# Full-width weight tiles for some products of the larger experts in a two-block network kernel

## The chip, the cores and the metric

One core of one Trainium2 chip runs the whole program in one launch. The metric is the device time of a launch in microseconds. In the profile TensorE is PE (its weight loads are PEld), VectorE is DVE, ScalarE is ACT, GpSimd is POOL, and SyncE, which issues the DMAs, is SP.

## What is computed

Two blocks of a network over 256 tokens of width 1024, all in fp32: two layers (a mixer with a gated recurrence and differential attention, then a feed-forward net; a convolution mixer, then a mixture of experts), and after them two hybrid attention layers. What matters here is the mixture of experts. A router picks 2 of 8 experts for each token; each expert is a gated feed-forward net with a hidden width of 2816:

```python
def run_block(args):
    tok_idx, e = args
    xb = tokens[tok_idx]
    return (jax.nn.silu(xb @ w1[e]) * (xb @ w3[e])) @ w2[e]
```

Its rows are weighted with the gates and added back to the tokens that they came from.

## The kernel before, in words

All weights lie in one DRAM array, in the order of their use, cut into chunks of 16 blocks of 128 x 128 (1 MB). SP loads them into a ring of nine slots (`RING`), each as soon as the chunk that held its slot has been used up. An expert has 33 chunks: 22 of `w1` and `w3` (one for each tile of 128 hidden columns, `FT` = 22, with 2 x `KT` = 16 blocks) and 11 of `w2`.

The experts are ranked on the chip by their number of tokens, and each rank has a fixed capacity (`RANK_CAPS`, L42: 98, 88, 80, 72, 64, 64, 64; expert 0 has 64). `PLACES` (L45) sets the order: 64, 98, 64, 88, 80, 64, 72, 64 rows. An expert with 64 rows (`FEW`) has the tokens as the stationary operand and the weights as the moving one. The change leaves it alone. A larger one has the weights as the stationary operand and its n gathered tokens as the moving one, and goes through two functions:

- `hidden_tile` (L1704), called 22 times: for `w1` and `w3` (h) and for each of eight blocks of 128 inputs (kt) it multiplies. The 128 columns of a block are taken in two products of 64, one for each `side`: the left one writes PSUM partitions 0 to 63, the right one 64 to 127. The last product of a tile on each side tells `left_done` and `right_done`; ACT (L1934) and DVE (L2047) then make the hidden tile in `H`, and SP loads another chunk into the slot (L1679, L1680).
- `down` (L1715), called for each of 8 output tiles (o), sums over the 22 hidden tiles (m). Block number b = o * 22 + m lies in chunk b // 16. The last block of a chunk tells the sides' semaphores, and that of an output tile tells `y_left` and `y_right`. Between the output tiles PE turns the last result (`turn`, L1841) and adds it to its tokens (`place`, L1851).

```python
for c, side_done, _y, _g in sides:
    ins = pe.matmul(PS[c:c + 64, m % 4, h * T:h * T + n], w[:, h, kt, c:c + 64], src[:, kt, 0:n],
                    start=(kt == 0), stop=(kt == KT - 1))
```

An expert with 64 rows uses both widths already: `hidden_pair` (L1738) and `down_pair` (L1762) write one side each with 64 stationary columns, and between them stand the turns `turn_hidden` (L1748) and `spread_gates` (L1791) with 128. Other stages go through one helper line, L518, with operands of many widths.

Of the kernel before, what the change touches and what calls it, by code (L numbers as in the profile page):

```python
# [22 lines left out]
KT = D // P  # L23
T = 256
# [3 lines left out]
FT = FF // P  # L28
NE = 8
BLOCKS = 16  # L30
# [40 lines left out]
PRE_CH = MOD_CH + IN0_CH + OUT_CH + FFN_CH + MOD_CH + LAYERS * ADA_CH + PW1_CH + OUT_CH  # L71
STREAM_CH = PRE_CH + NE * EXPERT_CH + LAYERS * L2_CH
HOMES = (6144, 10752, 13104, 15968)

# [215 lines left out]
def build(nc, a):  # L292

    ctx = ExitStack()
    with ctx:
# [24 lines left out]
        PS = ctx.enter_context(nc.psum_tensor("PS", [P, 8, 512], F32))  # L320
# [20 lines left out]
        def area(at, n):  # L341
            return arena[:, at:at + n]

        landed = [ctx.enter_context(nc.semaphore(f"landed{i}")) for i in range(RING)]
        home_landed = [ctx.enter_context(nc.semaphore(f"home_landed{i}")) for i in range(len(HOMES))]
        ws = Stream(nc, ring, a["stream"], landed, [area(at, CH) for at in HOMES], home_landed, PRE_CH - OUT_CH + RING)
        late = ctx.enter_context(nc.semaphore("late_inputs"))
# [1134 lines left out]
        for m in range(KT):  # L1482
# [9 lines left out]
            stop = TAPS_BEFORE_GATE[m + 1] if m + 1 < KT else len(order)  # L1492
# [52 lines left out]
        H = area(0, FT * T).rearrange("p (k t) -> p k t", k=FT)  # L1545
# [18 lines left out]
        for t in range(2):  # L1564
            for kt in range(KT):
                steps.append(("pe!" if t + kt else "pe", lambda e, t=t, kt=kt: e.matmul(PS[:, 0, 8 * t:8 * t + 8], UX[:, kt, t * P:(t + 1) * P], ro[:, kt, :],
                                                                   start=(kt == 0), stop=(kt == KT - 1))))
# [85 lines left out]
        with Stage(nc, "experts", ["s1_built", "sg_built", "left_done", "right_done", "silu_ready", "hidden", "sg_turned", "pl_copied",  # L1653
# [49 lines left out]
            def _(pe):  # L1703
                def hidden_tile(e, m, src, n):  # L1704

                    w = ws.chunk(first + e * EXPERT_CH + m).rearrange("p (n k c) -> p n k c", n=2, k=KT)
                    for h in range(2):
                        for kt in range(KT):
                            for c, side_done, _y, _g in sides:
                                ins = pe.matmul(PS[c:c + 64, m % 4, h * T:h * T + n], w[:, h, kt, c:c + 64], src[:, kt, 0:n],  # L1710
                                                start=(kt == 0), stop=(kt == KT - 1))
                                if h == 1 and kt == KT - 1:
                                    ins.then_inc(side_done, 1)

                def down(e, o, n):  # L1715

                    for m in range(FT):
                        b = o * FT + m
                        g = first + e * EXPERT_CH + FT + b // BLOCKS
                        if b % BLOCKS == 0 or m == 0:  # L1720
                            ws.wait(pe, g)
                        if o == 0 and m >= FT - 3:
                            pe.wait_ge(hidden, e * FT + m + 1)
                        w = ws.chunk(g)[:, (b % BLOCKS) * P:(b % BLOCKS + 1) * P]
                        for c, side_done, y_done, _g in sides:
                            ins = pe.matmul(PS[c:c + 64, 4 + o % 2, 0:n], w[:, c:c + 64], H[:, m, 0:n],  # L1726
                                            start=(m == 0), stop=(m == FT - 1))
                            if m == FT - 1:
                                ins.then_inc(y_done, 1)
                            elif b % BLOCKS == BLOCKS - 1 and not FEW[e]:  # L1730
                                ins.then_inc(side_done, 1)
# [121 lines left out]
                def within_capacity():  # L1853
# [4 lines left out]
                    for e in range(NE):  # L1858
# [4 lines left out]
                        for m in range(FT):  # L1863
                            ws.wait(pe, first + e * EXPERT_CH + m)
                            if m >= 4:
                                pe.wait_ge(hidden, e * FT + m - 3)
                            elif e and m < 2:
                                pe.wait_ge(yc_copied, e * KT - 1 + m)
                            elif e:
                                pe.wait_ge(y_added, e * KT - 3 + m)  # L1870
                            hidden_tile(e, m, UCT, PLACES[e][1])
                            if m == 0 and e:
                                place_last(e - 1)
                            if m == 4:
                                spread_gates(e)
                        for o in range(KT):
                            if o >= 2:
                                pe.wait_ge(y_copied, turns_at[e] + o - 1)
                            else:
                                pe.wait_ge(hidden, e * FT + FT - 3)  # L1880
                            down(e, o, PLACES[e][1])
                            if o >= 1:
                                turn(e, o - 1)
                            if o >= 2:
                                place(e, o - 2)
                            if o == KT - 2 and e + 1 < NE:
                                pe.wait_ge(s1_built, 2 * e + 4)
                                gather(e + 1, 0)
# [7 lines left out]
                def over():  # L1896

                    for e in range(NE):
                        for m in range(FT):
                            ws.wait(pe, first + e * EXPERT_CH + m)  # L1900
                            if e * FT + m >= 4:
                                pe.wait_ge(hidden, e * FT + m - 3)
                            hidden_tile(e, m, UX, T)
                        pe.wait_ge(gd_built, e + 1)
                        if e:
                            pe.wait_ge(gb_copied, e)
                        for t in range(2):
                            ins = pe.matmul(PS[:, 6, t * P:(t + 1) * P], ones, GD[:, t, :], start=True, stop=True)
                        ins.then_inc(gate_spread, 1)
                        pe.wait_ge(hidden, e * FT + FT - 3)  # L1910
                        for o in range(KT):
                            if e * KT + o >= 2:
                                pe.wait_ge(weighted, e * KT + o - 1)
                            down(e, o, T)
# [894 lines left out]
```

## Time and profile before

| | |
|---|---|
| median of the runs shown | 2013.85 us (2008.72, 2013.85, 2016.44) |
| profiled execution, its own time | 2011.3 us |
| its span | 2009.5 us |
| PE busy | 1806.1 us, 90%, 18202 matmuls |
| PE weight loads | 1474.0 us, 73%, 18202 |
| DVE, ACT, POOL busy | 825.6, 391.2, 2.3 us |
| mean granted TensorE clock | 0.945 of full |
| read from HBM | 476 MB, 238 GB/s over the span |

The span is that from the first to the last instruction. A matmul's busy time runs from its start to its modelled end, so that matmuls in a row overlap, and a group's busy time is that of their union. "128*64 128x98" is a matmul with 128 rows and 64 columns of weights, whose moving operand has 98 columns (here: 98 tokens). Idle time of an engine is named after what ended it; "issue" is idle time for which the profile shows no releaser. The experts' stage lasts from about 783 to 1486 us.

### The profile page before, as it was taken

The numbers are of one execution on the slowest core, as the hardware profiler recorded it, in microseconds if no ns is written. First come the engines' busy times: TensorE is split into PE (matmuls) and PEld (weight loads), VectorE is DVE, ScalarE is ACT, GpSimd is POOL, SyncE is SP. The second block draws the span as 40 slices with busy tenths as digits, with TensorE's granted clock in tenths as the row PEclk, the third lists the DMA queues.
The fourth block names the chain that finished last, engine by engine and source line by source line (L and its number), as shares of the span: only waits on it lengthen the run. The fifth ranks groups of instructions, "written<-read, shape, count | busy, mean of one in ns | idle before, by whom it ended". The sixth has DMA issues, their size and how long they took to land. (4 is left out here: it accounts for less than half of the span.)

```text
span 2009.5 us, 43104 instructions
## 1 busy us (share of the span) xinstructions
PE 1806.1 (90%) x18202; PEld 1474.0 (73%) x18202; DVE 825.6 (41%) x2248; ACT 391.2 (19%) x1107; POOL 2.3 (0%) x6
## 2 busy tenths in 40 slices
PE   6999897999989887999988989978969998899987
PEld 4686666888868765789687887777658876688766
DVE  3756562778958812111110101011123766227651
ACT  3332333000014232000000000000021233112331
POOL 0000000000000000000000000000000000000000
PEclk8999998999999886999999999999989988899988
DMA  9622332899973222999999999999983412234100
GB/s 391 242 106 89 121 143 88 313 359 354 382 287 126 98 112 106 398 417 345 388 419 390 326 368 354 421 418 370 377 367 126 168 64 84 84 126 168 43 1 21
DMA packets 67909, 480.22 MB, mean 239 GB/s; under 512 B 7424, under 2 KB 9728, under 8 KB 9856
## 3 DMA queue, kind: packets, MB, share of 16 engines
q1 hardware_dynamic: 67712, 477.39, 60.7%
q8 instruction: 148, 2.42, 0.5%
q14 instruction: 49, 0.40, 0.1%
HBM read 476.32 MB, written 1.05 MB: 238 GB/s over the span
## 5 line engine op out<-in xcount | busy, mean ns | idle before, releaser
L518 PE MATMUL PS<-sb_U,sb_ring 128*128 128x256 f32 (+1 forms) x1456 | 376.5, 417 | 16.3 <-PEq L249 9.9
L518 PEld LDWEIGHTS PS<-sb_U,sb_ring 128*128 128x128 f32 x1456 | 284.3, 198 | 96.1 <-issue 59.6
L1710 PE MATMUL PS<-sb_arena,sb_ring 128*64 128x98 f32 (+3 forms) x5632 | 221.8, 239 | 38.4 <-issue 36.3
L1710 PEld LDWEIGHTS PS<-sb_arena,sb_ring 128*64 128x64 f32 x5632 | 214.6, 139 | 46.5 <-issue 43.6
L1738 PE MATMUL PS<-sb_ring,sb_arena 128*64 128x256 f32 x1344 | 158.4, 384 | 4.8 <-issue 4.2
L518 PE MATMUL PS<-sb_arena 128*64 128x128 f32 (+9 forms) x884 | 153.7, 350 | 7.2 <-DVE sb_arena L751 4.4
L789 PE MATMUL PS<-sb_U,sb_ring 128*128 128x256 f32 x704 | 155.5, 383 | 4.7 <-PEq L249 4.7
L789 PEld LDWEIGHTS PS<-sb_U,sb_ring 128*128 128x128 f32 x704 | 134.8, 192 | 25.3 <-issue 7.4
L518 PEld LDWEIGHTS PS<-sb_arena 64*128 64x128 f32 (+4 forms) x884 | 108.9, 176 | 46.0 <-issue 25.7
L374 DVE SCALAR_TENSOR_TENSOR sb_arena<-sb_ring,sb_cs,sb_arena 128x256 f32<-128x256 f32 x280 | 135.8, 485 | 10.0
L1738 PEld LDWEIGHTS PS<-sb_ring,sb_arena 128*64 128x64 f32 x1344 | 98.3, 137 | 51.5 <-issue 7.1
L518 PE MATMUL PS<-sb_YT,sb_ring 128*128 128x256 f32 x512 | 125.5, 401 | 3.9 <-ACT sb_YT L677 2.0
L1726 PE MATMUL PS<-sb_arena,sb_ring 128*64 128x98 f32 (+3 forms) x2816 | 111.6, 238 | 11.6 <-issue 11.6
L2047 DVE TENSOR_TENSOR sb_arena<-PS,sb_arena 128x98 f32<-128x98 f32 (+3 forms) x88 | 21.7, 246 | 239.0 <-ACT sb_arena L1934 239.0
L1726 PEld LDWEIGHTS PS<-sb_arena,sb_ring 128*64 128x64 f32 x2816 | 105.8, 137 | 19.0 <-issue 13.1
L518 PEld LDWEIGHTS PS<-sb_YT,sb_ring 128*128 128x128 f32 x512 | 100.0, 201 | 19.3 <-issue 5.9
L518 PE MATMUL PS<-sb_ring,sb_U 128*128 128x256 f32 x448 | 103.0, 386 | 0.0
L518 PEld LDWEIGHTS PS<-sb_ring,sb_U 128*128 128x128 f32 x448 | 85.8, 193 | 16.3 <-issue 5.1
L1762 PE MATMUL PS<-sb_ring,sb_arena 128*64 128x128 f32 x1408 | 84.9, 274 | 11.9 <-DMA sb_ring<-stream 11.9
L1762 PEld LDWEIGHTS PS<-sb_ring,sb_arena 128*64 128x64 f32 x1408 | 78.6, 137 | 17.1 <-DMA sb_ring<-stream 14.5
L374 DVE SCALAR_TENSOR_TENSOR sb_arena<-sb_ring,sb_small,sb_arena 128x256 f32<-128x256 f32 x168 | 81.5, 485 | 6.0
L809 PE MATMUL PS<-sb_arena,sb_ring 128*128 128x256 f32 x352 | 78.5, 382 | 0.0
(344 smaller groups left out, 1622.6 us busy)
## 6 DMA issues: line engine op xcount, KB each, us to landing
sb_ring<-stream SPq DMA_DIRECT2D x446, 1024.0 KB, 8.2
sb_arena<-stream SPq DMA_DIRECT2D x4, 1024.0 KB, 7.9
sb_consts<-consts SPq DMA_DIRECT2D x1, 1773.5 KB, 26.3
sb_U<-ctxT SPq DMA_DIRECT2D x1, 1024.0 KB, 7.5
sb_XT<-xT SPq DMA_DIRECT2D x1, 1024.0 KB, 9.3
out<-sb_XT SPq DMA_DIRECT2D x8, 128.0 KB, 2.0
sb_small<-small SPq DMA_DIRECT2D x1, 292.0 KB, 2.7
sb_consts<-consts SPq DMA_DIRECT2D x1, 129.0 KB, 2.7
```

What stands on the lines that cost most here:

```text
L374: ins = dve.scalar_tensor_tensor(out=o, in0=w[:, :, kt, :], scalar=vec[:, kt:kt + 1], in1=o, op0=ALU.mult, op1=ALU.add)
L518: ins = pe.transpose(o, l, r) if t.turn else pe.matmul(o, l, r, start=s, stop=e)
L789: ins = pe.matmul(PS[:, m % 4, h * T:(h + 1) * T], w[:, h, kt, :], src[:, kt, :], start=(kt == 0), stop=(kt == KT - 1))
L809: ins = pe.matmul(PS[:, 4 + o % 3, 0:T], w[:, (b % BLOCKS) * P:(b % BLOCKS + 1) * P], H[:, m, :], start=(m == 0), stop=(m == FT - 1))
L1710: ins = pe.matmul(PS[c:c + 64, m % 4, h * T:h * T + n], w[:, h, kt, c:c + 64], src[:, kt, 0:n], start=(kt == 0), stop=(kt == KT - 1))
L1726: ins = pe.matmul(PS[c:c + 64, 4 + o % 2, 0:n], w[:, c:c + 64], H[:, m, 0:n], start=(m == 0), stop=(m == FT - 1))
L1738: ins = pe.matmul(PS[c:c + HALF, j % 4, 0:2 * P].rearrange("p (n c) -> p n c", n=2), UCT[:, kt, 0:HALF], ws_[z][:, :, kt, :], start=(kt == ...
L1762: ins = pe.matmul(PS[c:c + HALF, 4 + q % 2, 0:P], H[:, m // 2, HALF * (m % 2):HALF * (m % 2 + 1)], ws.chunk(g)[:, (b % BLOCKS) * P:(b % BL ...
L2047: dve.tensor_tensor(H[:, m, 0:n], PS[:, m % 4, T:T + n], EX[:, m % 2, 0:n], ALU.mult).then_inc(hidden, 1)
```

## The change

A table names, for each of the four larger capacities, which of eight products take all 128 columns of a block at once and write all 128 PSUM partitions. The first and the last product of a sum, and those that tell a semaphore, stay as they are. The code of the experts with 64 rows and of the case in which a capacity is exceeded (n = 256) does not change.

```diff
+WHOLE = {98: (2, 5), 88: (2, 5), 80: (2, 4, 6), 72: (2, 4, 6)}
...
                     for h in range(2):
                         for kt in range(KT):
+                            if kt in WHOLE.get(n, ()):
+                                pe.matmul(PS[:, m % 4, h * T:h * T + n], w[:, h, kt, :], src[:, kt, 0:n], start=False, stop=False)
+                                continue
                             for c, side_done, _y, _g in sides:
                                 ins = pe.matmul(PS[c:c + 64, m % 4, h * T:h * T + n], w[:, h, kt, c:c + 64], src[:, kt, 0:n],
                                                 start=(kt == 0), stop=(kt == KT - 1))
...
                         w = ws.chunk(g)[:, (b % BLOCKS) * P:(b % BLOCKS + 1) * P]
+                        if m % KT in WHOLE.get(n, ()) and 0 < m < FT - 1 and b % BLOCKS < BLOCKS - 1:
+                            pe.matmul(PS[:, 4 + o % 2, 0:n], w, H[:, m, 0:n], start=False, stop=False)
+                            continue
                         for c, side_done, y_done, _g in sides:
                             ins = pe.matmul(PS[c:c + 64, 4 + o % 2, 0:n], w[:, c:c + 64], H[:, m, 0:n],
                                             start=(m == 0), stop=(m == FT - 1))
```

## Rows read from the trace of the kernel before

**Rows 1.** Durations at lines 1710 and 1726: count, ns min/median/max, first and last start.

```profile
L1710 PE MATMUL PS<-sb_arena,sb_ring x5632: 222/237/342, 852.5 to 1374.6; 128*64 128x98 f32 x49, 128*64 128x88 f32 x49, 128*64 128x72 f32 x49, 128*64 128x80 f32 x48
L1726 PE MATMUL PS<-sb_arena,sb_ring x2816: 222/238/299, 919.4 to 1408.8; 128*64 128x98 f32 x47, 128*64 128x88 f32 x47, 128*64 128x80 f32 x47, 128*64 128x72 f32 x47
```

**Rows 2.** Groups by shape in the stage: busy us, mean ns | idle before, releaser.

```profile
L1710 PE MATMUL PS<-sb_arena,sb_ring 128*64 128x98 f32 x1408 | 62.0, 248 | 5.0 <-issue 4.3 <-ACT sb_arena L1973 0.7
L1710 PE MATMUL PS<-sb_arena,sb_ring 128*64 128x72 f32 x1408 | 50.2, 234 | 15.2 <-issue 14.6 <-ACT sb_arena L1973 0.6
L1726 PE MATMUL PS<-sb_arena,sb_ring 128*64 128x98 f32 x704 | 31.3, 249 | 0.0
```

**Rows 3.** Timeline of PE: start us, us, merged rows of line 1710.

```profile
867.48 4.70 PE L1710 MATMUL PS<-sb_arena,sb_ring 128*64 128x98 f32 x106
...
1053.93 5.07 PE L1710 MATMUL PS<-sb_arena,sb_ring 128*64 128x88 f32 x127 [1.03 <-issue]
1060.04 1.20 PE L1710 MATMUL PS<-sb_arena,sb_ring 128*64 128x88 f32 x25 [1.03 <-issue]
...
1166.92 4.30 PE L1710 MATMUL PS<-sb_arena,sb_ring 128*64 128x80 f32 x118 [1.23 <-issue]
...
1341.76 4.17 PE L1710 MATMUL PS<-sb_arena,sb_ring 128*64 128x72 f32 x127 [2.02 <-issue]
1347.73 4.22 PE L1710 MATMUL PS<-sb_arena,sb_ring 128*64 128x72 f32 x127 [1.81 <-issue]
1353.98 5.80 PE L1710 MATMUL PS<-sb_arena,sb_ring 128*64 128x72 f32 x127 [2.03 <-issue]
```

**Rows 4.** Stretches: us, busy us by engine, clock, DMA share, GB/s; PE's late chunks.

```profile
852.50:919.50 67.00, 62.67 (x1416) 60.75 (x1418) 7.09 (x26) 5.58 (x22) 0.00 (x0) 1.00 1.00 407
919.50:954.70 35.20, 35.20 (x755) 32.60 (x751) 4.11 (x12) 2.41 (x9) 0.00 (x0) 1.00 0.88 332
1032.00:1099.80 67.80, 57.48 (x1417) 55.01 (x1419) 6.87 (x26) 5.38 (x22) 0.00 (x0) 1.00 1.00 404
1099.80:1135.00 35.20, 33.12 (x756) 30.15 (x752) 4.08 (x12) 2.38 (x9) 0.00 (x0) 1.00 0.91 320
1137.60:1198.40 60.80, 53.59 (x1417) 51.75 (x1418) 6.84 (x27) 5.25 (x22) 0.00 (x0) 0.97 0.93 351
1198.40:1233.00 34.60, 30.80 (x757) 27.85 (x752) 4.07 (x12) 2.28 (x9) 0.00 (x0) 1.00 0.95 362
1309.10:1374.70 65.60, 50.95 (x1418) 49.12 (x1420) 6.48 (x26) 5.10 (x22) 0.00 (x0) 0.95 1.01 416
1374.70:1409.00 34.30, 28.60 (x755) 25.75 (x752) 4.06 (x12) 2.23 (x9) 0.00 (x0) 1.00 0.94 349
...
PE PS L1762 <- DMA sb_ring<-stream: 11.9, 11, 2.1
```

**Rows 5.** Packets by queue, of the span and of 1341.76 to 1366.45 us.

```profile
q8 instruction: 148, 2.42, 0.5%
...
q1 hardware_dynamic: 1409, 10.25, 100.2%
q8 instruction: 4, 0.07, 1.1%
```

**Rows 6.** Timeline of PE, line 518, full width and then half width.

```profile
1683.85 0.60 PE L518 MATMUL PS<-sb_U,sb_ring 128*128 128x256 f32 x2
1684.28 0.38 PE L518 MATMUL PS<-sb_consts,sb_U 128*128 128x128 f32 x2
1684.50 0.60 PE L518 MATMUL PS<-sb_arena,sb_consts 128*128 128x256 f32 x2
1685.03 0.54 PE L518 MATMUL PS<-sb_arena 128*64 128x128 f32 x5
```

**Rows 7.** Timeline of PE around a turn, alone and before two more full-width matmuls.

```profile
790.40 0.38 PE L1738 MATMUL PS<-sb_ring,sb_arena 128*64 128x256 f32 x2
790.71 0.33 PE L1748 MATMUL PS<-sb_consts,sb_arena 128*128 128x128 f32 x1
790.97 0.43 PE L1738 MATMUL PS<-sb_ring,sb_arena 128*64 128x256 f32 x1
791.24 0.38 PE L1738 MATMUL PS<-sb_ring,sb_arena 128*64 128x256 f32 x1
...
794.04 0.38 PE L1738 MATMUL PS<-sb_ring,sb_arena 128*64 128x256 f32 x1
794.26 0.38 PE L1738 MATMUL PS<-sb_ring,sb_arena 128*64 128x256 f32 x1
794.57 0.33 PE L1748 MATMUL PS<-sb_consts,sb_arena 128*128 128x128 f32 x1
794.74 0.38 PE L1791 MATMUL PS<-sb_consts,sb_arena 128*128 128x128 f32 x2
795.05 0.44 PE L1738 MATMUL PS<-sb_arena 128*64 128x256 f32 x2
```

**Rows 8.** Timeline of PE, full-width matmuls with one moving column.

```profile
312.53 0.58 PE L518 MATMUL PS<-sb_consts,sb_arena 128*128 128x1 f32 x4 [0.68 <-DVE sb_arena L1402]
```

**Rows 9.** Stretches of the 72-row expert with the clock at half.

```profile
1330.60:1333.90 3.30, 3.30 (x62) 3.30 (x58) 0.23 (x1) 0.23 (x1) 0.00 (x0) 0.50 1.02 422
1354.50:1357.80 3.30, 3.30 (x62) 3.30 (x60) 0.00 (x0) 0.17 (x1) 0.00 (x0) 0.50 1.03 425
```

## The prediction

> **What bounds the kernel now.** I began with the stretches of the changed experts, because two lines there issue 8,448 of the 18,202 matmuls [rows 1, 2]. A program's fp32 product is two passes of the array, a weight load and a matmul each: 22 tiles x 2 halves x 8 products x 2 sides is 704 products, and the form has 1408 matmuls. The passes of the two 64-column sides run beside each other, so a pair of passes advances together. What a pair takes comes from the long merged rows: start of the first to start of the last, which is the row's time less one matmul's duration. That is (4.70 - 0.247) us over 105 steps, twice, so 0.085 us for 98 rows; likewise 0.077 (88 rows), 0.0695 (80) and 0.0625 (72) [rows 1, 3]. I call this s. It is the rows divided by 1.2 GHz, plus 2 to 3 ns: streaming sets it, and narrow weights load behind it.
>
> The stretches are longer than this. The hidden part of the 72-row expert takes 65.6 us, though 704 pairs of passes need only 44.0 [rows 3, 4]. What is missing are stops by "issue" [rows 2, 3]: in the 72-row expert PE runs 127 matmuls, stands for 1.8 to 2.0 us, runs 127 again. 127 or 128 matmuls with their loads are 256 instructions, and in 24.7 us the instruction queue brought four packets, one per stop, while the weight stream took 100.2% of the DMA engines [rows 3, 5]. All 148 such packets and 2.42 MB for 36,404 PE instructions give 246 instructions each [rows 5]. So I read the stops as PE waiting for its own code behind the weight stream: a block of 256 comes every 6.1 to 6.25 us (1053.93 to 1060.04, 1347.73 to 1353.98), however few rows are streamed. Work of 128 pairs of passes at 98 rows (5.4 us) almost fills this, at 72 rows (4.0 us) it leaves 2 us. DMA is full there, but its weights are not late: where they are late the idle time names the DMA, and those matmuls are of the 64-row experts, which don't change [rows 4]. The chain that ended last covers 2% of the span and says nothing on this stage.
>
> **What the change removes.** A pair of products is 8 PE instructions, a whole one 4. Whole products: in the hidden part 22 x 2 x 2 = 88 for 98 and 88 rows, 22 x 2 x 3 = 132 for 80 and 72. In the down part, m = 2, 5, 10, 13, 18 over 8 outputs, less the two at a chunk's last block (blocks 79 and 159), is 38; m = 2, 4, 6, 10, 12, 14, 18, 20 gives 64. So 126, 126, 196 and 196: 644 in all, and 2,576 PE instructions fewer of 36,404. Streaming is not saved, since the two sides already ran together: full-width passes of 256 rows stand 0.215 us apart (1684.28 - 1683.85 over two), and the half-width ones of 256 rows advance just as fast a pair (794.04 to 794.26) [rows 6, 7]. PSUM, ACT, DVE, SP and every wait keep their work: the products that carry a semaphore stay pairs.
>
> **What it adds.** The kernel already goes between the half-width and the full-width array, and each crossing shows. Into full width: the last 256-row passes start at 790.40, the turn at 790.71, so 0.31 where 0.213 is streaming; into half width, between plain products: the second 256-row pass starts 0.215 after 1684.50, the first narrow one at 1685.03, so again 0.31 [rows 6, 7]. That is 0.095 per crossing, either way, with no semaphore between. Second, the first pass behind a crossing has nothing before it that hides its load: the first half-width passes start at 790.97, the second at 791.24, so 0.265 for 0.213 (+0.052), and the 128-row full-width passes at 794.57 and 794.74, so 0.165 for 0.11 [rows 6, 7]. In the change every whole product stands alone between pairs, so it brings two crossings. From the last pair of passes before it:
> - to its first pass: s + 0.095;
> - first to second pass: 0.165. The moving side is shorter than the 128 rows of that row, but the second 128-column load must also end, and full-width passes with one moving row still stand (0.58 - 0.25)/3 = 0.11 apart [rows 8], so I take no less;
> - to the next pair: s + 0.095; and that pair's passes stand s + 0.052 apart.
>
> The sum is 3s + 0.407 where before it was 4s. So a whole product costs 0.407 - s more than the pair it replaces: 0.322, 0.330, 0.338 and 0.345 us. Times 126, 126, 196, 196: 40.6 + 41.6 + 66.2 + 67.6 = 216 us of PE time.
>
> **What hides part of it.** The stops for code go, as 256 instructions now last 9 us and more: eight products of 98 rows take 16 x 0.085 + 2 x 0.322 = 2.0 us and are 56 instructions. What they gave away is each stretch less its passes and its other work, 1.3 us at the head of a hidden part (turns and placings, by the prices above) and 5.3 in a down part (35.2 - 352 x 0.085, in the stretch without a stop) [rows 2, 4]:
> - hidden: 67.0 - 59.8 - 1.3 = 5.9; 67.8 - 54.2 - 1.3 = 12.3; 60.8 - 48.9 - 1.3 = 10.6; 65.6 - 44.0 - 1.3 = 20.3;
> - down: 0; 35.2 - 27.1 - 5.3 = 2.8; 34.6 - 24.5 - 5.3 = 4.8; 34.3 - 22.0 - 5.3 = 7.0.
>
> Together 63.7 us (it holds the gaps, the refilling after each, and a few short falls of the clock). Then PE is the bound alone, and the weight stream has time to spare: the 98-row hidden part would last some 88 us for 22 chunks of 1.05 MB that need 2.5 us each at the 416 GB/s seen. The 64-row experts begin with the ring as full as now, since down parts are already slower than the stream (DMA share 0.88 to 0.95) [rows 4]; I take nothing from them.
>
> Net: 216 - 64 = +152 us. On the profiled execution (2011.3 us, its span 2009.5) that is 2163; the median shown is 2.5 us above that execution, so I say **2166 us**.
>
> **A rule weighed.** The rows show the load exposed behind each crossing, 0.052 to 0.055 us [rows 6, 7]. The Trainium skill, "TensorE: Matmul & The Clock Gate", section Part 2 step 1, says that PE pulls a weight load ahead of matmuls in flight into a background buffer, so that it costs nothing. Taken alone, it would leave a whole product its two crossings only, and the time would be the lowest of the bounds below. The rows speak against that here, and the sum goes by them.
>
> **Bounds.** Down: if no load were exposed and the short passes kept s, a whole product costs 2 x 0.095, in all 122 us, net +59 (2073). With crossings and 0.11 between its passes: 0.19 + 2 x (0.11 - s), in all 172, net +108 (2122). Up: a single full-width pass between half-width ones left after 0.26 for 0.107 of streaming (790.71 to 790.97), that is 0.15 and not 0.095 [rows 7]; if this holds for the second pass too, 35 us more (2201). I take the middle since the rows for two full-width passes (794.57, 794.74, then 795.05) show 0.095 at the exit [rows 7].
>
> **Rivals.**
> - *No crossing is paid* (0.07). If products that only add into the same PSUM rows passed without a drain, only the floor of 0.11 stays: 2 x (0.11 - s) each, 49 us of work. The code for a hidden part shrinks from 2816 to 2464 or 2288 instructions, at 6.15/256 us each to 59 and 55 us, below the work of 65.5, 61.3, 60.9 and 57.8 us. Against 261.2 now that is -15.7, the down parts come out 1.1 longer: about 1999, **faster**. It decides if a crossing costs under some 0.02 us. For it: the code stops are real, and this is what fewer instructions are good for. Against: crossings between plain products cost 0.095 too [rows 6].
> - *Loads and crossings overlap* (0.11): 2073 to 2122, as above.
> - *The clock gives way* (0.10). The granted clock fell to 0.5, the level of 1.2 GHz, at 1354.5 and at 1330.6, each time behind stops of PE of about 2 us [rows 3, 9]. The block of 127 matmuls that holds the first of these took 5.80 us where its neighbours took 4.17: 1.63 us lost in 3.3 us at the lower level [rows 3, 9]. The change takes these stops away, which speaks against the rival, but puts a drain in front of and behind each whole product, and stretches so full of crossings don't occur before. If half of the work of the hidden parts at 80 and 72 rows (95 + 91 = 186 us) ran at the lower level, it would take 1 / (1 - 1.63 / 3.3) = 2 times as long: +93, so 2259.
> - *The change does not do what it says* (0.01): 128-column weights are cut into narrow passes again and nothing moves. Against it, full-width products stand in the trace as 128*128 [rows 6].
>
> **The numbers.** Forecast 0.71, the cases above with their chances beside it. The range 2095 to 2225 holds it with the bound of 2201 and part of the overlapping case. About 0.5% (10 us) can be told from no change. Slower 0.92 (forecast, overlap, clock), same 0.02, faster 0.06.
>
> **What would show it.** Right: the hidden part of the 98-row expert from 67 to about 88 us, of the 72-row one from 65.6 to about 91; the issue idle before both lines near nothing; DMA share in these stretches down to 0.7; rows of whole products 0.18 after the pair before, 0.165 apart. Wrong: whole products starting s after the pair, or stretches shorter than 65 us.

## The result, and the profile after

The change makes the kernel slower: 2197.06 us against 2011.28 us, a ratio of 1.0924 (95% interval 1.0894 to 1.0955). The profiled execution took 2195.9 us, its span is 2194.1. The forecast was 2166 with a range of 2095 to 2225: the way and the mechanism were right. The difference between the two kernels was forecast as +152 us and is +186, so the price was too low by 34 us.

Of the page, first busy time by engine, then groups of PE by shape (busy us, mean ns | idle before, releaser), which answer to [rows 2]:

```profile
PE 2037.2 (93%) x16914; PEld 1592.9 (73%) x16914; DVE 825.4 (38%) x2248; ACT 390.8 (18%) x1107; POOL 2.3 (0%) x6
```

```profile
L1715 PE MATMUL PS<-sb_arena,sb_ring 128*64 128x98 f32 x1056 | 64.8, 256 | 0.7 <-ACT sb_arena L1981 0.7
L1715 PE MATMUL PS<-sb_arena,sb_ring 128*64 128x72 f32 x880 | 57.3, 241 | 0.6 <-ACT sb_arena L1981 0.6
L1712 PE MATMUL PS<-sb_arena,sb_ring 128*128 128x98 f32 x176 | 40.8, 314 | 0.0
L1712 PE MATMUL PS<-sb_arena,sb_ring 128*128 128x72 f32 x264 | 58.3, 303 | 0.0
```

18202 - 16914 = 1288 matmuls and as many loads are gone, as counted: 2,576 instructions, since the two programs have 43,104 and 40,528. The 14.6 us of "issue" before the 72-row matmuls are gone too. PE is busy 231 us longer. The stretches of the larger experts, hidden and down part in turn (us, busy us and count for PE, PEld, DVE, ACT and POOL, clock, DMA share, GB/s), answer to [rows 4]:

```profile
850.03:943.90 93.87, 93.87 (x1238) 73.97 (x1240) 7.07 (x26) 5.58 (x22) 0.00 (x0) 1.00 0.79 293
943.90:993.50 49.60, 49.60 (x683) 38.72 (x678) 4.11 (x12) 2.41 (x9) 0.00 (x0) 1.00 0.67 234
1071.16:1159.80 88.64, 88.64 (x1240) 70.97 (x1242) 6.87 (x26) 5.37 (x22) 0.00 (x0) 1.00 0.82 312
1159.80:1206.90 47.10, 47.10 (x681) 37.29 (x678) 4.08 (x12) 2.38 (x9) 0.00 (x0) 1.00 0.68 245
1209.41:1311.10 101.69, 101.69 (x1151) 78.23 (x1152) 6.82 (x27) 5.24 (x22) 0.00 (x0) 1.00 0.63 226
1311.10:1366.00 54.90, 54.90 (x629) 41.45 (x626) 4.07 (x12) 2.28 (x9) 0.00 (x0) 1.00 0.60 212
1442.85:1540.70 97.85, 97.85 (x1152) 77.04 (x1154) 6.48 (x26) 5.10 (x22) 0.00 (x0) 1.00 0.76 288
1540.70:1593.70 53.00, 53.00 (x629) 40.91 (x627) 4.06 (x12) 2.23 (x9) 0.00 (x0) 1.00 0.62 219
```

Every stretch is filled by PE, at full clock, and the weight stream has pauses (DMA share 0.60 to 0.82). Together they last 586.7 us where [rows 4] add up to 400.5: +186.2, which is the whole difference of the medians (185.8). The spans of the two profiled executions differ by 184.6, so what was gained or lost elsewhere is under 2 us. One whole product, in the timeline of PE (start us, us, merged rows; each line from its own narrow window, so that single starts can be read), at 98 and at 72 rows:

```profile
853.31 0.26 PE L1715 MATMUL PS<-sb_arena,sb_ring 128*64 128x98 f32 x2
853.50 0.46 PE L1712 MATMUL PS<-sb_arena,sb_ring 128*128 128x98 f32 x2
853.69 0.28 PE L1712 MATMUL PS<-sb_arena,sb_ring 128*128 128x98 f32 x1
853.89 0.39 PE L1715 MATMUL PS<-sb_arena,sb_ring 128*64 128x98 f32 x4
...
1445.45 0.44 PE L1712 MATMUL PS<-sb_arena,sb_ring 128*128 128x72 f32 x2
1445.61 0.28 PE L1712 MATMUL PS<-sb_arena,sb_ring 128*128 128x72 f32 x1
1445.82 0.35 PE L1715 MATMUL PS<-sb_arena,sb_ring 128*64 128x72 f32 x4
```

At 98 rows the last pair of passes starts at 853.31, the two full-width passes at 853.50 and 853.69, the next pair at 853.89, and its second passes at 853.89 + 0.39 - 0.256 = 854.02. So 0.19 + 0.19 + 0.20 + 0.13 = 0.71 us, where four steps of 0.085 stood before: 0.37 us more for a product. (0.256 is the mean of the 98-row narrow matmuls above.) The forecast had 0.18 + 0.165 + 0.18 + 0.137. At 72 rows the steps are 0.16 between the two passes and 0.21 to the next pair; the forecast had 0.165 and 0.1575. The entry and the step behind are as forecast. What is off is the time from the first full-width pass to the next pair: 0.39 us at 98 rows and 0.37 at 72, for 0.345 and 0.3225.

These single readings stand for all. Over the 644 whole products in the trace, the medians of the step between the two passes are 0.188, 0.180, 0.173 and 0.167 us at 98, 88, 80 and 72 rows, and the step to the next pair is 0.205 us at all four. The four steps add up to 0.712, 0.688, 0.668 and 0.648 us, which is 0.372, 0.380, 0.390 and 0.398 over 4s. Times 126, 126, 196 and 196, that is 249 us of PE time, where the forecast had 216.

### The profile page after: what moved, and what is told of

It is laid out like the page before. It is cut to its first block and busy times, and to the rows that moved or that the text cites. A ratio compares the mean times of both kernels' runs of the same rounds, so it can differ in the third digit from the quotient of the medians.

```text
span 2194.1 us, 40528 instructions
## 1 busy us (share of the span) xinstructions
PE 2037.2 (93%) x16914; PEld 1592.9 (73%) x16914; DVE 825.4 (38%) x2248; ACT 390.8 (18%) x1107; POOL 2.3 (0%) x6
## 5 line engine op out<-in xcount | busy, mean ns | idle before, releaser
L1715 PE MATMUL PS<-sb_arena,sb_ring 128*64 128x98 f32 (+3 forms) x3872 | 242.6, 248 | 1.9 <-ACT sb_arena L1981 1.9
L1712 PE MATMUL PS<-sb_arena,sb_ring 128*128 128x72 f32 (+3 forms) x880 | 198.3, 307 | 0.0
L1715 PEld LDWEIGHTS PS<-sb_arena,sb_ring 128*64 128x64 f32 x3872 | 167.4, 135 | 41.5 <-ACT sb_arena L1981 2.8
L1712 PEld LDWEIGHTS PS<-sb_arena,sb_ring 128*128 128x128 f32 x880 | 130.9, 188 | 42.3
L1746 PEld LDWEIGHTS PS<-sb_ring,sb_arena 128*64 128x64 f32 x1344 | 98.7, 138 | 54.0 <-issue 8.5
L1734 PE MATMUL PS<-sb_arena,sb_ring 128*64 128x98 f32 (+3 forms) x2000 | 124.5, 248 | 0.0
L1734 PEld LDWEIGHTS PS<-sb_arena,sb_ring 128*64 128x64 f32 x2000 | 86.5, 136 | 22.7 <-ACT sb_arena L1999 5.3
L1731 PE MATMUL PS<-sb_arena,sb_ring 128*128 128x72 f32 (+3 forms) x408 | 91.8, 307 | 0.0
```

Source lines behind the costliest of these rows:

```text
L1712: pe.matmul(PS[:, m % 4, h * T:h * T + n], w[:, h, kt, :], src[:, kt, 0:n], start=False, stop=False)
L1731: pe.matmul(PS[:, 4 + o % 2, 0:n], w, H[:, m, 0:n], start=False, stop=False)
L1746: ins = pe.matmul(PS[c:c + HALF, j % 4, 0:2 * P].rearrange("p (n c) -> p n c", n=2), UCT[:, kt, 0:HALF], ws_[z][:, :, kt, :], start=(kt == ...
```

## The experiments

The two numbers fit one rule, an assumption at this point, which I tested below. A whole product has two passes, each with a weight load of 128 columns. Let a load take 128 / 1.2 GHz = 0.107 us (full-width passes with one moving row stand 0.11 apart [rows 8]), and let both loads show in full, one after the other. Then come one streaming and the crossing: 0.214 + s + 0.095 is 0.394 us at 98 rows and 0.3715 at 72. A run of g whole products (neighbours, with no pair between them) then costs 2 crossings, 2g loads, and what surrounds them. I call it the load rule.

**Whole products as neighbours** (`e1_adjacent`). The same number in a hidden tile, but in runs.

```diff
-WHOLE = {98: (2, 5), 88: (2, 5), 80: (2, 4, 6), 72: (2, 4, 6)}
+WHOLE = {98: (2, 3), 88: (2, 3), 80: (2, 3, 4), 72: (2, 3, 4)}
```

> As the change, but the whole products are neighbours: kt and m mod 8 = 2, 3 (98 and 88 rows) or 2, 3, 4 (80 and 72), 668 of them in 268 runs in place of 644 runs of one. Theory (two crossings of 0.095 us for a run of whole products, and every full-width pass shows its own weight load of 0.107 us): a run of g costs 0.24 + 0.214 g - (2g - 1) s more than the pairs, in all 134 us of PE work, of which some 60 us fill stops: 2085 us; hidden part of the 98-row expert 79 us and of the 72-row one 70 us, where the change has 94 and 98. Rival (the price belongs to a product that adds to both sides' PSUM rows, or to its weights, and not to the crossing): each of the 668 costs 0.37 to 0.39 again, about 2205 us, with stretches as long as in the change.

Measured: 2087.27 us, ratio 1.0383 (1.0341 to 1.0425). The hidden parts at 98 and 72 rows:

```profile
857.40:937.30 79.90, 79.88 (x1240) 69.55 (x1242) 7.08 (x26) 5.58 (x22) 0.00 (x0) 1.00 0.90 343
1376.25:1447.90 71.65, 71.65 (x1156) 64.28 (x1158) 6.48 (x26) 5.10 (x22) 0.00 (x0) 1.00 0.99 378
```

79.9 and 71.7 us for 79 and 70 expected, where the change has 93.9 and 97.9. There are 668 whole products, more than in the change, and the kernel is 110 us faster than the change: most of the price is paid for going between the widths, and not for a product that adds to both sides' rows.

**Nearly everything whole** (`e2_all_wide`). The tests in the two places become

```diff
-                            if kt in WHOLE.get(n, ()):
+                            if n in WHOLE and not (h == 1 and kt == KT - 1):
...
-                        if m % KT in WHOLE.get(n, ()) and 0 < m < FT - 1 and b % BLOCKS < BLOCKS - 1:
+                        if n in WHOLE and m < FT - 1 and b % BLOCKS < BLOCKS - 1:
```

> Nearly all products of the four larger experts whole: in the hidden part all but the last of each tile, in the down part all but the last of an output tile and of a chunk. Theory (crossing paid once per run, then 0.107 to 0.110 us a full-width pass whatever the rows): every hidden part lasts about the same, 81 to 83 us, the down parts 47 to 48, together +116 us: 2127 us. Rival (streaming sets a full-width pass, and the load is hidden once the array stays full width): hidden parts of 98 rows 62 and 72 rows 47 us or the weight stream's 55, so below 2000 us. Rival (a price per whole product of 0.38 us): far above 2500 us.

Measured: 2133.18 us, ratio 1.0599 (1.0546 to 1.0652). The hidden parts at 98 and 72 rows, and one run in the timeline:

```profile
851.60:936.90 85.30, 85.26 (x754) 80.19 (x754) 7.08 (x26) 5.62 (x22) 0.00 (x0) 1.00 0.85 322
1404.50:1488.40 83.90, 83.89 (x755) 80.22 (x755) 6.49 (x26) 5.11 (x22) 0.00 (x0) 1.00 0.87 332
```

```profile
859.95 3.59 PE L1712 MATMUL PS<-sb_arena,sb_ring 128*128 128x98 f32 x30
863.47 0.39 PE L1715 MATMUL PS<-sb_arena,sb_ring 128*64 128x98 f32 x4
```

85.3 and 83.9 us: nearly the same for 98 and for 72 rows, 2.3 and 0.9 us over the top of what I expected. From 859.95 to the next pair at 863.47 are 3.52 us; less 0.18 for the last streaming and the crossing, 30 passes take 0.111 each. So with no crossing between, the load sets a full-width pass (0.111 us, slightly over the 0.107 of the rule; over the 660 passes of a hidden part that is 3 us). Even alone it is more than a pair of half-width passes at any of these capacities (0.0625 to 0.085).

**Full width with 72 weight columns** (`e11_72cols`). This puts the load rule to the test in the change itself; columns 72 to 127 of the whole products are left out, so this kernel computes something else and serves for its time only.

```diff
-                                pe.matmul(PS[:, m % 4, h * T:h * T + n], w[:, h, kt, :], src[:, kt, 0:n], start=False, stop=False)
+                                pe.matmul(PS[0:72, m % 4, h * T:h * T + n], w[:, h, kt, 0:72], src[:, kt, 0:n], start=False, stop=False)
...
-                            pe.matmul(PS[:, 4 + o % 2, 0:n], w, H[:, m, 0:n], start=False, stop=False)
+                            pe.matmul(PS[0:72, 4 + o % 2, 0:n], w[:, 0:72], H[:, m, 0:n], start=False, stop=False)
```

> As the change, each whole product once between pairs, but with 72 of its 128 weight columns: the full-width array is still used, and columns 72 to 127 of these products are left out. Theory (a whole product lasts from its start to the next pair two unhidden loads of 0.107 us, one streaming and a crossing; a load takes its columns divided by 1.2 GHz): a load falls to 0.060 us, the second hides behind the first streaming, and the product lasts 0.06 + 2 s + 0.095 where it lasted 0.214 + s + 0.095: 0.325 us for 0.394 at 98 rows, 0.28 for 0.372 at 72 rows. Over 644 products 53 us less: 2144 us. Rival (the 0.205 us at its exit and the s + 0.104 between its passes are the array's drain and have nothing to do with the load): unchanged, 2197 us.

Measured: 2143.82 us (2139.69 and 2147.94; 1.0666 against before, 1.0547 to 1.0785), where 2144 was expected and 2197 by the rival. PE's timeline at 98 rows, and the recorded weight loads of the line (busy us, mean ns | idle before), in this run and in the change:

```profile
900.30 0.39 PE L1712 MATMUL PS<-sb_arena,sb_ring 128*72 128x98 f32 x2
900.62 0.30 PE L1715 MATMUL PS<-sb_arena,sb_ring 128*64 128x98 f32 x2
```

```profile
L1712 PEld LDWEIGHTS PS<-sb_arena,sb_ring 128*72 128x72 f32 x880 | 89.9, 141 | 42.3
L1712 PEld LDWEIGHTS PS<-sb_arena,sb_ring 128*128 128x128 f32 x880 | 130.9, 188 | 42.3
```

0.32 us from the first pass to the next pair, for 0.325 expected and 0.39 with 128 columns. At 72 rows the medians of the trace are 0.120 and 0.158, together 0.278 for 0.28. The entry of a whole product is the same in both runs (0.184 us at 98 rows): each still crosses twice, only its load got shorter. The recorded load fell by 0.047 us for 56 columns. The Trainium skill, "TensorE: Matmul & The Clock Gate", section LDWEIGHTS, has a load take its columns divided by 1.2 GHz: the runs agree, since 56 / 1.2 GHz is 0.047. The edit also writes 72 PSUM partitions in place of 128; no run varies that alone.

**Is it code that PE waits for?** The forecast took 64 us from the change's price, because stops of PE, read as waits for code, would be filled. The 644 products cost 249 us of PE time, and 186 were measured, so 63 were filled.

The trace of the kernel before shows the wait directly. I call a block of 256 instructions late when PE stops before it. The block at 1347.73 [rows 3] is late, and its packet of the instruction queue begins at 1345.35 and has landed at 1346.43. The view of 1345.3 to 1346.5 has it, and that of 1340.5 to 1345.2 has none:

```profile
q8 instruction: 1, 0.02, 5.6%
```

PE goes on 1.3 us after that landing. By the times in the traces, all ten late blocks of this hidden part begin 1.3 to 1.5 us after a packet has landed, and the nine of the 88-row part 1.2 to 1.6 us after. The reading was also tried by experiments.

More streaming with the same code (`e3_stream88`), in the 72-row expert:

```diff
-                                ins = pe.matmul(PS[c:c + 64, m % 4, h * T:h * T + n], w[:, h, kt, c:c + 64], src[:, kt, 0:n],
+                                ns = 88 if n == 72 else n
+                                ins = pe.matmul(PS[c:c + 64, m % 4, h * T:h * T + ns], w[:, h, kt, c:c + 64], src[:, kt, 0:ns],
```

> The kernel before, but the hidden part of the 72-row expert streams 88 columns per matmul (16 of them hold older rows and are not used). Theory (its stretch is set by the code, 256 instructions every 6.15 us, and PE has 2 us to spare in each block): 65.6 us become at most 68, the stops shrink from 2.0 to about 1.1 us, the whole within 3 us of before. Rival (PE's streaming sets it, and the stops are of fixed length): 704 pairs of passes times 0.0145, +10 us in this stretch and in the whole.

Measured: 2016.89 us, ratio 1.0003 (0.9979 to 1.0028). The stretch, and two of its blocks:

```profile
1316.70:1383.00 66.30, 56.85 (x1418) 54.84 (x1420) 6.48 (x26) 5.10 (x22) 0.00 (x0) 1.00 1.01 413
```

```profile
1349.49 5.01 PE L1711 MATMUL PS<-sb_arena,sb_ring 128*64 128x88 f32 x127 [0.99 <-issue]
1355.55 5.07 PE L1711 MATMUL PS<-sb_arena,sb_ring 128*64 128x88 f32 x127 [1.05 <-issue]
```

66.3 us for 65.6: 22% more streaming cost 0.7 us. A block of 127 matmuls still comes every 6.06 us, and the stop before it shrank from 2.0 to 1.0 us, by what the matmuls grew. The nine late blocks of this part begin 1.3 to 1.5 us after a packet, as before. Streaming is not the limit there, and the stops have no length of their own.

Two attempts to add code without work gave nothing. In `e4_nops` an empty instruction (`pe.nop()`) stood behind each of the 352 pairs of products, in `e5_waits` a wait that was long fulfilled:

> The kernel before with one empty PE instruction after each of the 352 pairs of products in the hidden part of the 72-row expert (and, where a sum is for 72 rows, nowhere else). Theory (code arrives at 256 instructions per 6.15 us): 352 x 6.15 / 256 = +8.5 us in this stretch, and a stop comes after every 114 matmuls instead of 128. [...]

> The kernel before with one wait on a semaphore that has long been told, behind each of the 352 pairs of products in the hidden part of the 72-row expert: a PE instruction that stands in the code (the empty instruction of the run before was dropped, and that run had as many instructions as before). Theory (code arrives at 256 instructions per 6.15 us): stops come after some 114 matmuls instead of 128, and the stretch gains 352 x 6.15 / 256 = 8.5 us, to 74. Rival (stops come from a count of matmuls or from the weight stream): stops still 128 matmuls apart; the waits' own time at 0.05 us each fits into the 2 us of a stop, so the stretch stays within 2 us of 65.6.

The compiled programs have 43,104 and 43,105 instructions where before has 43,104, so both are before once more: 2013.45 us, 1.0007 (0.9987 to 1.0026), and 2009.40 us, 1.0002 (0.9979 to 1.0025). `e8_extra` adds instructions that stay, 88 products of one moving column:

```diff
+                            if n == 72 and kt in (2, 5):
+                                pe.matmul(PS[0:64, 6, 500:501], w[:, h, kt, 0:64], src[:, kt, 0:1], start=True, stop=True)
```

> The kernel before with 88 more products in the hidden part of the 72-row expert, four per tile, each of 64 columns and one moving column into a spare PSUM bank: 352 more PE instructions with next to no streaming (the waits of the run before were dropped or merged, its program had one instruction more). Theory (code arrives at 256 instructions per 6.15 us): +8.5 us in this stretch, to 74, with stops of 1 to 2 us still standing 128 matmuls apart. Rival (PE's work counts and the stops have room): 176 passes of at most 0.055 us fit into the stops, or cost up to 9 us only if nothing of them is hidden; told apart by the stops, which the rival leaves as long as they are and which by the theory get shorter by the added work.

Measured: 2019.25 us, ratio 1.0035 (1.0009 to 1.0061), some 7 us more, with 352 instructions more. The stretch, then two parts of it, then the starts of three late blocks:

```profile
1310.30:1380.70 70.40, 58.99 (x1593) 56.93 (x1595) 6.48 (x26) 5.12 (x22) 0.00 (x0) 0.98 0.97 389
1325.00:1349.80 24.80, 20.05 (x508) 19.20 (x509) 2.08 (x9) 1.88 (x8) 0.00 (x0) 0.93 1.01 419
1349.80:1372.60 22.80, 18.19 (x509) 17.68 (x508) 1.63 (x7) 1.62 (x7) 0.00 (x0) 1.00 0.95 357
```

```profile
1349.85 0.60 PE L1710 MATMUL PS<-sb_arena,sb_ring 128*64 128x72 f32 x12 [1.81 <-issue]
1355.32 0.35 PE L1710 MATMUL PS<-sb_arena,sb_ring 128*64 128x72 f32 x5 [0.93 <-issue]
1360.96 0.35 PE L1710 MATMUL PS<-sb_arena,sb_ring 128*64 128x72 f32 x5 [1.09 <-issue]
```

It lasts 70.4 us: +4.8, neither the 8.5 of a fixed pace nor the 0 to 2 of a stop with room. Its idle time by "issue" fell from 14.6 to 10.1 us (both forms), so some of the work was hidden, and time was added all the same. That is 13.6 ns for an instruction and not 24. The code's pace is no constant: both parts hold four blocks of 256 instructions, which took 24.8 us at a DMA share of 1.01 and 22.8 us at 0.95. In the second, blocks begin 5.5 and 5.6 us apart. So code came sooner while the weight stream left room. That this room is the cause is argued and not shown, since no run varies it alone, and the first part also has a short fall of the clock (0.93). The faster blocks explain some 2 of the 3.7 us that are missing to the 8.5.

**A use for the idea.** By the load rule and a pace of 24 ns per instruction, whole products can pay where the code is the limit, if they stand in one run per tile. `e9_runs` puts the run across the border between `w1` and `w3`, where no semaphore is told:

```diff
+IN_RUN = {88: ((7,), (0,)), 72: ((6, 7), (0, 1))}
+WIDE_DOWN = {72: (9, 10, 11)}
...
+                            if n in IN_RUN and kt in IN_RUN[n][h]:
+                                pe.matmul(PS[:, m % 4, h * T:h * T + n], w[:, h, kt, :], src[:, kt, 0:n],
+                                          start=(kt == 0), stop=(kt == KT - 1))
+                                continue
...
+                        if m in WIDE_DOWN.get(n, ()) and b % BLOCKS < BLOCKS - 1:
+                            pe.matmul(PS[:, 4 + o % 2, 0:n], w, H[:, m, 0:n], start=False, stop=False)
+                            continue
```

> What the sixth run was to be: there a name that another stage used too hid the table, and only the down part of the 72-row expert had whole products, 22 of them, which moved nothing. Now also 4 of 16 in each hidden tile at 72 rows and 2 of 16 at 88, in one run across the border of the halves. Theory: a run of g adds 0.24 + 0.22 g - (2g - 1) s to PE's work and takes 4 g instructions of 0.024 us from the code. Hidden part at 72 rows 60 us (65.7 before), at 88 rows 65 (67.9), the whole 5 to 9 us under before: 2002 to 2008. Rival (any crossing costs more than the code it saves, or the code's pace is not a fixed time per instruction): hidden parts no shorter than 65.5 and 67.5, the whole the same or slower.

Measured: 2005.43 us against 2012.54, ratio 0.9964 (0.9944 to 0.9984). The hidden parts at 72 and 88 rows:

```profile
1309.40:1370.80 61.40, 61.16 (x1240) 56.91 (x1242) 6.47 (x26) 5.12 (x22) 0.00 (x0) 1.00 1.01 419
1030.10:1095.20 65.10, 65.10 (x1330) 60.06 (x1332) 6.86 (x26) 5.39 (x22) 0.00 (x0) 1.00 1.01 415
```

61.4 and 65.1 us, for 60 and 65 expected and 65.6 and 67.8 before, with hardly a stop left. A part is given back right behind, where PE now stops more. In the down parts at 88 and 80 rows,

```profile
1095.10:1133.00 37.90, 33.72 (x757) 30.40 (x754) 4.08 (x12) 2.39 (x9) 0.00 (x0) 1.00 0.88 319
1194.40:1231.80 37.40, 31.27 (x757) 28.04 (x754) 4.06 (x12) 2.29 (x9) 0.00 (x0) 1.00 0.92 338
```

PE is idle for 4.2 and 6.1 us where it was for 2.1 and 3.8 [rows 4].

For such small differences one pair of traces is weak evidence. In the seven traces in which the 88-row expert's code is that of before, this expert takes 103.3 to 105.6 us from its first product to the next expert's (105.6 is the trace of before), and here 105.5: no gain from its whole products can be seen. The 72-row hidden part takes 61.4 us against 65.0 to 65.9 in the five traces with its old code, so the gain that stands clear is there.

`e10_more` has 6, 4 and 2 of 16 products whole at 72, 88 and 80 rows:

> As the run before with 6 of 16 at 72 rows, 4 at 88 and 2 at 80. Theory: PE's work is the limit again: hidden parts of 64 us (72 rows), 68 us (88 rows) and 60 to 61 us (80 rows, 60.9 before), the whole within 4 us of before. Rival (fewer instructions always pay once they stand in runs): faster than the run before.

Measured: 2009.91 us, ratio 0.9969 (0.9943 to 0.9995), hidden parts of 65.0, 68.0 and 60.5 us at 72, 88 and 80 rows, all three filled by PE, as expected within 1 us: PE's work is the limit again. On the whole it can't be told from `e9_runs`, though its median is higher. Two runs before these were spoiled by a name that another stage used as well, so that only 22 products of the 72-row down part were whole:

> The kernel before with whole products only where the code is the limit, in one run per tile across the border of the two halves: 4 of 16 in the hidden part of the 72-row expert, 2 of 16 at 88 rows, 3 of 22 in the down part at 72. Theory: a run of g adds 0.24 + 0.22 g - (2g - 1) s to PE's work and takes 4 g instructions of 0.024 us from the code. Per hidden tile at 72 rows work 2.72 and code 2.69 us against 2.98 now, at 88 rows 2.96 and 2.88 against 3.08; down 4.0 per output against 4.3. So 65.6 become 60, 67.8 become 65, 34.3 become 32, the whole 8 to 11 us less: 2003. Rival (any crossing costs more than the code it saves): no stretch shorter, the whole the same or slower.

> As the run before with more of them: 6 of 16 at 72 rows, 4 at 88, and 2 at 80. Theory: PE's work is the limit again: hidden parts of 64 us (72 rows), 68 us (88 rows) and 60 to 61 us (80 rows, 60.8 now), so the whole 2 to 5 us under before, 2009 to 2012. Rival (fewer instructions always pay once they stand in runs): faster than the run before.

`e6_runs` gave 2009.58 us, 0.9987 (0.9970 to 1.0004), `e7_more` 2012.56 us, 1.0008 (0.9989 to 1.0028): both are programs of 43,016 instructions, and no stretch of theirs stands clear of those of the other traces with the same code.

## Why the prediction was right, and what it mis-sized

- **Counts.** 644 whole products and 2,576 instructions: right. 43,104 - 40,528 is 2,576.
- **Crossings.** 0.095 us on either side of a whole product, from crossings in the kernel before [rows 6, 7]: right, as the entries measured 0.16 to 0.18 us, s + 0.10. The rival without them (0.07) is gone, by these entries and since runs of whole products (`e1_adjacent`) brought back 110 us. The Trainium skill says in "TensorEngine Tiling (Array Packing)", Key Properties, that a change of the tiling mode drains the array. Trace and runs agree, with 0.095 us as its price here, for which the page has no number.
- **First to second pass, and the exit.** This is the term that was mis-sized: "first to second pass: 0.165" and "to the next pair: s + 0.095". I took 0.165 from 794.57 and 794.74 [rows 7], two full-width matmuls that turn data. A turn's load of 128 columns shows as 0.14 us of PEld time where a weight block takes 0.19; by this difference, 0.05 us, it is about half of a real load. Of the turn's 0.165 us, 0.11 are its streaming of 128 rows, so only 0.055 of load are in it, and a product's load has 0.107. Measured: s + 0.104 between the passes, 0.188 us at 98 rows and 0.167 at 72. At the exit the second pass streams for less time than its load takes, so 0.205 us stand there at all rows, where s + 0.095 is 0.18 to 0.1575. Together the two steps are 0.048 us over the forecast at 98 rows and 0.050 at 72. All steps of the 644 products add up to 249 us for 216, which is 33 of the 34 us that the price lacks; the last one lies in what was hidden. The recorded loads of the 44 turns of hidden tiles, for the 188 ns of L1712 shown with `e11_72cols`:

```profile
L1756 PEld LDWEIGHTS PS<-sb_consts,sb_arena 128*128 128x128 f32 x44 | 6.1, 140 | 16.1 <-issue 16.1
```

- **The upper bound** of 0.15 at the exit, from the lone turn at 790.71, gave 2201. That it is near the result is luck. Of the row's 0.26 us, 0.107 of streaming and a crossing of 0.095 leave 0.058, which is the load of a turn, exposed behind the crossing into full width, and not a dearer exit; it happens to be near the 0.05 that the two longer loads add here.
- **What was hidden.** 64 us forecast, 63 measured: right. That PE waits there and not for streaming is shown by `e3_stream88`. That it waits for code is shown by the packets of the instruction queue, after whose landing each late block begins. That the code has a pace is borne out by `e9_runs` and in part by `e8_extra`, and the pace changes with the load of the DMA engines.
- **Signs.** The 98-row hidden part was to last about 88 us (the sum's own terms give 89) and the 72-row one about 91; they last 93.9 and 97.9, longer by the same loads.
- **Loads that overlap** (0.11, 2073 to 2122): the opposite held, loads are exposed more than I took. Behind a crossing there is nothing to hide the first one, and the first pass is too short to hide the second: with 72 weight columns (`e11_72cols`) the second is hidden and the kernel 53 us faster.
- **The clock** (0.10): it did not give way. All eight stretches ran at 1.00, where it had fallen for a moment behind stops in the kernel before [rows 9]. The 1.63 us that the prediction calls lost there cost the kernel no time: the next block of code began 6.22 us later all the same, and its stop was 0.41 us in place of 2.

```profile
1360.20 4.22 PE L1710 MATMUL PS<-sb_arena,sb_ring 128*64 128x72 f32 x127 [0.41 <-issue]
```

- **DMA.** Share in these stretches 0.60 to 0.82, forecast "down to 0.7". The four 64-row experts, which I left alone, took 295.8 us for 294.1.

## What to carry to other kernels

Two products of 64 weight columns side by side already stream as fast as one of 128 here, so putting them together saves instructions and never streaming; each change between the widths costs 0.095 us and leaves the next loads uncovered, in fp32 0.37 to 0.40 us for a lone whole product here. If the widths must be mixed, put all full-width products of a sum into one run, and only where PE stands still for another reason; here that gained 0.4% (0.2 to 0.6). When a cost is read from a neighbouring row, check that the row's load and its streaming are of the same size: a turn, with half the load and 128 streamed rows, is a poor stand-in for a product.

## What was not expected of the hardware

- PE can be held up by its own code while the DMA engines are full: a packet of 16 KB for 256 PE instructions, with a stop up to 2.2 us long, and late blocks mostly begin 6.0 to 6.4 us apart whether they stream 72 or 88 rows, each 1.2 to 1.6 us after a packet has landed. Added instructions cost 13.6 ns each. 352 fewer in the 72-row hidden part gained 4.2 us, 12 ns each, until PE's own work was the limit.
- A full-width fp32 pass is bounded by its weight load (0.111 us at 98 rows; at 72 rows the hidden part of `e2_all_wide` lasts as long within 1.4 us). From s = rows / 1.2 GHz + 0.003 us one can estimate that streaming takes as long at some 130 rows; half-width loads of both sides together stay hidden down to 72 rows (0.0625 us per pair of passes), so at few rows two narrow products are faster than a whole one even without any crossing.
